# Folded DFTs and narrower pooling products in a pool/Fourier/MoE encoder block

### What does this kernel compute?

```python
u = rmsnorm(x, g_mix) @ w_in                     # 256 x 2048
u_pool = u[:, :1024]                             # 4 groups of 256 channels
u_four = u[:, 1024:]                             # 4 heads of 256 channels
p = mean of a centred window of 2/4/8/16 tokens (clipped at the ends) - u_pool
p = (p @ w_pool[g]) * pool_scale
f = real(fft2(u_four[head], axes=(tokens, channels), norm="ortho")) @ w_fourier[head]
x = x + concat(p, f) @ w_out
h2 = rmsnorm(x, g_ffn)
x = x + top1-group / top2-expert SwiGLU MoE(h2)  # 16 experts, FF 512
y = rmsnorm(x, g_final)
```

### What was edited?

Token DFT: for the Fourier half, the last step of the input projection no longer stores the two token halves of `u` but their sum and difference. Even output frequencies then need only the sum, odd ones only the difference, so each output takes one matmul with a contraction of 128. Channel DFT: from the token DFT's result DVE forms sum and difference of the two channel halves, and again each output takes one matmul. Its output channels come out as evens, then odds, and the rows of `w_fourier` are loaded in that order. The unfolding at the end works on even and odd frequencies apart. Window means: each token half is multiplied only with the 136 output tokens that it reaches. The order on TensorE becomes means 0 and 1, token DFT 0 and 1, means 2 and 3, token DFT 2 and 3. ACT copies the means out (DVE did before) and only the low half of the token DFT.

```diff
+        U_MEAN, U_AB = (0, 1, 4, 5), (2, 3, 6, 7)
+        QUART = SEQ // 4
+        REACH = SEQ // 2 + max(WINDOWS) // 2
...
-                                   (8, TC * SEQ, dft_channels.rearrange("(s p) n -> p s n", p=P)),
+                                   (8, SEQ, dft_channels.rearrange("(s p) n -> p s n", p=P)),
-                                   (11, 0, w_fourier.rearrange("g (s p) n -> p (g s) n", p=P))):
+                                   (11, 0, w_fourier.rearrange("g (p s) n -> p g (s n)", p=P))):
...
-            for h in range(HEADS):
-                if h % 2 == 0:
-                    pe.wait_ge(u_out, NB - 1 + h // 2)
-                    pe.wait_ge(u_out_act, NB - 1 + h // 2)
+            def token_dft(h):
                 for c in range(HC):
-                    for s in range(TC):
-                        col = D // 2 + h * HD + c * P
-                        last = nc.tensor.matmul(bank[h][:, c * SEQ:(c + 1) * SEQ], u[:, s, col:col + P],
-                                                slot[8][:, s * SEQ:(s + 1) * SEQ], start=s == 0, stop=s == TC - 1)
+                    col = D // 2 + h * HD + c * P
+                    for odd in range(2):
+                        dst = bank[h][:, c * SEQ:(c + 1) * SEQ].rearrange("p (a b n) -> p a b n", a=2, b=2)[:, :, odd]
+                        last = nc.tensor.matmul(dst, u[:, odd, col:col + P],
+                                                slot[8][:, odd * P:(odd + 1) * P].rearrange("p (a n) -> p a n", a=2),
+                                                start=True, stop=True)
                 last.then_inc(unit_done, 1)
-            for g in range(POOL_GROUPS):
+            def window_means(g):
                 for c in range(HC):
                     for s in range(TC):
                         col = g * HD + c * P
-                        last = nc.tensor.matmul(bank[4 + g][:, c * SEQ:(c + 1) * SEQ], u[:, s, col:col + P],
-                                                slot[9][:, (g * TC + s) * SEQ:(g * TC + s + 1) * SEQ],
-                                                start=s == 0, stop=s == TC - 1)
+                        a, b = ((0, REACH), (SEQ - REACH, SEQ))[s]
+                        last = nc.tensor.matmul(bank[4 + g][:, c * SEQ + a:c * SEQ + b], u[:, s, col:col + P],
+                                                slot[9][:, (g * TC + s) * SEQ + a:(g * TC + s) * SEQ + b],
+                                                start=s == 0, stop=s == TC - 1, skip_group_check=True)
                 last.then_inc(unit_done, 1)
+            pe.wait_ge(slot_full[9], 16)
+            for g in range(POOL_GROUPS):
+                if g == 2:
+                    pe.wait_ge(slot_full[8], 32)
+                    pe.wait_ge(folded, 1)
+                    token_dft(0)
+                    token_dft(1)
+                window_means(g)
+            pe.wait_ge(folded, 2)
+            token_dft(2)
+            token_dft(3)
             for h in range(HEADS):
-                pe.wait_ge(unit_act, h + 1)
-                for c in range(HC):
+                pe.wait_ge(unit_dve, h + 1)
+                for odd in range(2):
                     for part, (a, b) in enumerate(((0, N_COS), (N_COS, SEQ))):
-                        for s in range(HC):
-                            wcol = TC * SEQ + (part * HC + s) * HD + c * P
-                            last = nc.tensor.matmul(bank[h][:, c * SEQ + a:c * SEQ + b], slot[8][:, wcol:wcol + P],
-                                                    ab[:, h, s * SEQ + a:s * SEQ + b],
-                                                    start=s == 0, stop=s == HC - 1)
+                        wcol = SEQ + part * HD + odd * P
+                        last = nc.tensor.matmul(bank[h][:, odd * SEQ + a:odd * SEQ + b], slot[8][:, wcol:wcol + P],
+                                                ab[:, h, odd * SEQ + a:odd * SEQ + b], start=True, stop=True)
...
                 # ACT
-                nc.scalar.mul(u[:, 0, b * BLK:(b + 1) * BLK], bank[2 * (b % 2)][:, :], rinv[:, 0:1]).then_inc(u_out_act, 1)
+                if b == NB - 1:
+                    act.wait_ge(folded, 1)
+                dst = u[:, 0, b * BLK:(b + 1) * BLK] if b < NB // 2 else junk[:]
+                nc.scalar.mul(dst, bank[2 * (b % 2)][:, :], rinv[:, 0:1]).then_inc(u_out_act, 1)
...
-            for h in range(HEADS):
-                act.wait_ge(unit_done, U_AB + h + 1)
-                nc.scalar.copy(ab[:, h], bank[h][:, :]).then_inc(unit_act, 1)
+            for pair in range(2):
+                for g in (2 * pair, 2 * pair + 1):
+                    act.wait_ge(unit_done, U_MEAN[g] + 1)
+                    nc.scalar.copy(pooled[:, g], bank[4 + g][:, :]).then_inc(unit_act, 1)
+                for h in (2 * pair, 2 * pair + 1):
+                    act.wait_ge(unit_done, U_AB[h] + 1)
+                    nc.scalar.copy(ab[:, h, 0:SEQ], bank[h][:, 0:SEQ]).then_inc(low_out, 1)
...
                 # DVE, u_block
+                dve.wait_ge(u_out_act, b + 1)
+                nc.vector.scalar_tensor_tensor(out=u[:, 0, cols], in0=src[:, :], scalar=rinv[:, 1:2], in1=junk[:],
+                                               op0=ALU.mult, op1=ALU.add)
+                nc.vector.scalar_tensor_tensor(out=u[:, 1, cols], in0=src[:, :], scalar=minus[:], in1=junk[:],
+                                               op0=ALU.mult, op1=ALU.add).then_inc(folded, 1)
...
+            for h in range(HEADS):
+                dve.wait_ge(low_out, h + 1)
+                low, high = ab[:, h, 0:SEQ], bank[h][:, SEQ:2 * SEQ]
+                nc.vector.tensor_tensor(ab[:, h, SEQ:], low, high, ALU.subtract)
+                nc.vector.tensor_tensor(low, low, high, ALU.add).then_inc(unit_dve, 1)
...
-            for g in range(POOL_GROUPS):
-                dve.wait_ge(unit_done, U_MEAN + g + 1)
-                nc.vector.tensor_copy(pooled[:, g], bank[4 + g][:, :]).then_inc(unit_dve, 1)
...
-                nc.vector.tensor_tensor(to[:, :, 1:mid_k], both[:, :, 1:mid_k], both[:, :, N_COS:SEQ], ALU.subtract)
-                nc.vector.tensor_tensor(to[:, :, SEQ - 1:mid_k:-1], both[:, :, 1:mid_k], both[:, :, N_COS:SEQ],
-                                        ALU.add).then_inc(unit_dve, 1)
+                for odd in range(2):
+                    cos = both[:, :, odd * QUART + 1 - odd:(odd + 1) * QUART]
+                    sin = both[:, :, mid_k + odd * QUART + 1 - odd:mid_k + (odd + 1) * QUART]
+                    k = 2 - odd
+                    nc.vector.tensor_tensor(to[:, :, k:mid_k:2], cos, sin, ALU.subtract)
+                    last = nc.vector.tensor_tensor(to[:, :, SEQ - k:mid_k:-2], cos, sin, ALU.add)
+                last.then_inc(unit_dve, 1)
```

More of the change, by code:

```diff
@@ L95, in build @@
         rinv2 = sb("rinv2", [P, TC])
+        minus = sb("minus", [P, 1])
         sel = sb("sel", [P, TC, EXPERTS])
@@ L175, in build @@
         u_out_act = sem("u_out_act")
+        folded = sem("folded")
+        low_out = sem("low_out")
         unit_done = sem("unit_done")
@@ L223, in build @@
         HALVES = 2 * NB * NB
-        U_AB, U_MEAN, U_PQ, U_WP, U_WF, UNITS = 0, 4, 8, 12, 16, 20
+        U_MEAN, U_AB = (0, 1, 4, 5), (2, 3, 6, 7)
+        U_PQ, U_WP, U_WF, UNITS = 8, 12, 16, 20
         U_GATHER, U_PUT, U_ACT, U_SCATTER, SWAPS = 0, 4, 5, 6, 14
         N_COS = SEQ // 2 + 1
+        QUART = SEQ // 4
+        REACH = SEQ // 2 + max(WINDOWS) // 2
         ORDER = [*range(MIX_SLOTS, SLOTS - LATE_SLOTS), *range(MIX_SLOTS), *range(SLOTS - LATE_SLOTS, SLOTS)]
@@ L391, in _ @@
                             turn_x(g + 1)
-            pe.wait_ge(slot_full[8], 32)
-            for h in range(HEADS):
-                if h % 2 == 0:
-                    pe.wait_ge(u_out, NB - 1 + h // 2)
-                    pe.wait_ge(u_out_act, NB - 1 + h // 2)
+            def token_dft(h):
+                for c in range(HC):
+                    col = D // 2 + h * HD + c * P
[4 more added lines that the diff above has]
+                                                start=True, stop=True)
+                last.then_inc(unit_done, 1)
+            def window_means(g):
                 for c in range(HC):
                     for s in range(TC):
-                        col = D // 2 + h * HD + c * P
-                        last = nc.tensor.matmul(bank[h][:, c * SEQ:(c + 1) * SEQ], u[:, s, col:col + P],
-                                                slot[8][:, s * SEQ:(s + 1) * SEQ], start=s == 0, stop=s == TC - 1)
+                        col = g * HD + c * P
+                        a, b = ((0, REACH), (SEQ - REACH, SEQ))[s]
+                        last = nc.tensor.matmul(bank[4 + g][:, c * SEQ + a:c * SEQ + b], u[:, s, col:col + P],
+                                                slot[9][:, (g * TC + s) * SEQ + a:(g * TC + s) * SEQ + b],
+                                                start=s == 0, stop=s == TC - 1, skip_group_check=True)
                 last.then_inc(unit_done, 1)
@@ L406, in _ @@
```

(41 more changed lines are left out.)

### Where does the old version spend its time?

One profiled execution on the slowest core, in us unless ns is written; L12 is line 12 of the kernel. 1 busy time (PEld: TensorE's weight loads), 2 busy tenths in 40 slices (PEclk: granted clock), 3 DMA queues, 4 the chain that ended last, 5 costly groups with the idle time before them and its releaser, 6 DMA issues.

```text
span 766.3 us, 8337 instructions
## 1 busy us (share of the span) xinstructions
PE 712.6 (93%) x3316; PEld 384.7 (50%) x3316; DVE 197.2 (26%) x362; ACT 176.0 (23%) x309; POOL 11.7 (2%) x14
## 2 busy tenths in 40 slices
PE   6999999999997999998998998999899899899993
PEld 4878889887775523533442353353244335235331
DVE  2654425354456011111101301111110130121113
ACT  3563432334442201101110110120111112011004
POOL 0000000000000000000000000000000000000023
PEclk9999999999999999999999999999999999999997
DMA  8899831156958799999999999999999999999602
GB/s 293 292 357 303 288 122 56 54 168 221 357 189 312 252 368 419 410 373 412 416 373 416 416 385 385 410 417 355 418 413 356 413 413 387 403 418 400 230 0 109
DMA packets 78468, 244.79 MB, mean 319 GB/s; under 512 B 7280, under 2 KB 11248, under 8 KB 78320
## 3 DMA queue, kind: packets, MB, share of 16 engines
q1 hardware_dynamic: 77632, 243.21, 84.0%
q10 hardware_dynamic: 816, 1.31, 0.5%
HBM read 242.40 MB, written 2.10 MB: 319 GB/s over the span
## 4 chain that ended last, share of the span: by engine, by line
PE 90%; DVE 3%; ACT 3%; issue 2%; DMA 1%; SPq 0%; DVEq 0%; ACTq 0%
PE bank L533 29%; PE bank L547 16%; PE bank L516 8%; PE bank L370 8%; PE bank L558 8%; PE bank L372 7%; PE bank L371 7%; DMA slot<-in_w_in 1%; PE bank L420 1%; PE bank L430 1%; PE bank L402 1%; PE bank L439 1%; PE bank L410 1%; DVE picked L997 1%; DVE act_rows L1009 1%
## 5 line engine op out<-in xcount | busy, mean ns | idle before, releaser
L533 PE MATMUL bank<-slot,picked 128*64 128x512 f32 x1024 | 226.8, 595 | 6.6 <-DVE picked L997 6.6
L533 PEld LDWEIGHTS bank<-slot,picked 128*64 128x64 f32 x1024 | 70.8, 137 | 139.1 <-issue 133.3
L547 PE MATMUL bank<-slot,act_cols 128*64 128x512 f32 x512 | 120.1, 624 | 6.3 <-ACT act_cols L729 3.4
L813 DVE TENSOR_TENSOR w_lo<-slot,w_hi 128x1024 fp32r<-128x1024 f32 x64 | 78.3, 1225 | 106.6 <-ACT w_hi L629 106.6
L370 PE MATMUL bank<-w_hi,tr_hi 128*128 128x512 f32 x256 | 102.3, 399 | 2.4 <-DVE tr_lo L806 2.1
L372 PE MATMUL bank<-w_hi,tr_lo 128*128 128x512 f32 x256 | 100.8, 394 | 0.0
L371 PE MATMUL bank<-w_lo,tr_hi 128*128 128x512 f32 x256 | 100.4, 392 | 0.0
L629 ACT CAST w_hi<-slot 128x1024 fp32r<-128x1024 f32 x64 | 67.0, 1048 | 101.2 <-PE bank L372 94.8
L1018 DVE TENSOR_TENSOR xs<-bank,xs 128x512 f32<-128x512 f32 x64 | 44.2, 691 | 160.9 <-PE bank L558 160.9
L547 PEld LDWEIGHTS bank<-slot,act_cols 128*64 128x64 f32 x512 | 39.6, 143 | 80.7 <-issue 80.7
L516 PEld LDWEIGHTS bank<-pick,u 128*128 128x128 f32 x512 | 59.0, 192 | 20.5 <-issue 15.2
(11 more groups left out here) (123 smaller groups left out, 268.2 us busy)
## 6 DMA issues: line engine op xcount, KB each, us to landing
slot<-in_w_gate SPq DMA_DIRECT2D x64, 1024.0 KB, 14.3
slot<-in_w_up SPq DMA_DIRECT2D x64, 1024.0 KB, 15.5
slot<-in_w_down SPq DMA_DIRECT2D x64, 1024.0 KB, 9.4
slot<-in_w_out SPq DMA_DIRECT2D x16, 1024.0 KB, 5.1
slot<-in_w_in SPq DMA_DIRECT2D x15, 1024.0 KB, 11.1
xs<-in_x SPq DMA_DIRECT2D x4, 512.0 KB, 10.1
out_y<-u SPq DMA_DIRECT2D x4, 512.0 KB, 3.8
slot<-in_w_in SPq DMA_DIRECT2D x2, 512.0 KB, 8.6
```

The costliest lines, as they stand in the source:

```text
L533: last = nc.tensor.matmul(bank[which][e * CAP:(e + 1) * CAP, :], picked[:, kk, e * CAP:(e + 1) * CAP], slot[s][:, at:at + BLK], start=kk = ...
L547: last = nc.tensor.matmul(bank[2 + 2 * half + n][e * CAP:(e + 1) * CAP, :], act_cols[:, c, e * CAP:(e + 1) * CAP], slot[s][:, at:at + BLK] ...
L813: nc.vector.tensor_tensor(w_lo[:, h], slot[j % MIX_SLOTS][:, h * HALF:(h + 1) * HALF], w_hi[:, h].bitcast(f32), ALU.subtract).then_inc(lo_ ...
```

### What were the times without the change?

| quantity | value |
|---|---|
| time, median of 3 runs | 769.58 us (767.96 to 769.74) |
| span of the profiled execution | 766.3 us |
| TensorE busy | 712.6 us (93%) |
| VectorE (DVE) busy | 197.2 us (26%) |
| ScalarE (ACT) busy | 176.0 us (23%) |
| chain that ended last | PE 90%, DVE 3%, ACT 3%, issue 2%, DMA 1% |
| DMA over the span | 244.79 MB, 319 GB/s |

### Faster or slower?

Run time went down by 1.4%.

The changed kernel takes 758.99 us (758.30 to 759.59, 4 runs) beside 769.66 us of the kernel before in the same comparison: ratio 0.9858, 95% interval 0.9835 to 0.9882. The medians lie 10.67 us apart. The forecast was 759.8 us, range 757.5 to 763.0.

What follows compares the result with a forecast made beforehand. The prediction took TensorE, never waiting in the mixing stage, as the bound. Savings of 3.3 (token DFT), 3.1 (means) and 3.6 us (channel DFT) sum to 10.0, with a wait of some tenths possible: 759.8 us, 80% range 757.5 to 763.0.

Steps and rivals of the forecast that it cites:

- TensorE's chain sets the end here: Mixing stage: TensorE never waits, each step starting as the one before ends; the change acts inside these 21.08 us.
- The sizes of the three savings: Mixing stage on TensorE: token DFT saves 3.3 us, window means 3.1, channel DFT 3.6, sum 10.0.
- wait of some tenths: Channel DFT: sums and differences of heads 2 and 3 ready at about 9.4 us, wanted at 9.3 and 10.2; possible wait.
- The slope behind them: fp32 products on TensorE: 216 ns per instruction at 256 columns, 113 at 127 to 129, so about 120 at 136.
- the new work on DVE and ACT is hidden: Mixing stage: added folding and unfolding run behind TensorE's products; only the per-head sums and differences might cause a wait.
- The final unfolding: End of mixing stage: five DVE operations a head, about 1.2 us instead of 0.85, hidden behind the pool projection's 6.8 us.
- The folding of the last block of `u`: Before the token DFT: an ACT scaling and two DVE passes of about 0.75 us, hidden behind 3.7 us of TensorE work.
- the end of the stage releases the expert loads: After the mixing stage: the experts' loads are released by its end, so output projection and experts all shift with it.
- The way to slower: Mixing stage: 64-column output pieces halve TensorE's write speed (3.3 us lost), four heads wait 3 us each; 772 us, chance 0.02.

### Why was the prediction right?

**The main cause.** The change takes 10.1 us of products off TensorE in the mixing stage, between the input and the output projection, where TensorE never waits, and everything behind shifts by that. The stage fell from 34.82 to 24.70 us, and the first expert pair began 107.17 us behind the stage's end before and 107.24 after; the time fell by 10.67 us (medians 769.66 and 758.99, ratio 0.9858, interval 0.9835 to 0.9882, which is 9.1 to 12.7 us). Built up part by part, the narrow means alone took 3.20 us off the stage, the folded token DFT 3.35 more, the folded channel DFT 3.57 more, and the measured times followed: 766.65, 763.47 and 758.99 us, from about 770. The 0.55 us by which the medians fell more than the stage lie within the interval and say nothing.

**That TensorE's chain sets the end here: right.** Each step began where the one before it ended, before and after. With the narrow means alone, in the old order and with the old copies, the channel DFT began the moment the shortened means ended.

**The sizes of the three savings: right.** They were counted as instructions times an interval read from the old trace, 113 ns at 128 columns and an interpolated 120 at 136. Expected for means, token DFT and channel DFT were 3.1, 3.3 and 3.6 us, sum 10.0; put in one after the other the parts took 3.20, 3.35 and 3.57 off the stage, sum 10.12. The intervals themselves came out at 119 ns for the means and 112 for both DFTs. The forecast time lies 9.8 us below the 769.6 of the kernel before, a little less than that sum, in line with the wait of some tenths that was thought possible.

**The slope behind them does not hold for narrower products.** The 120 ns at 136 columns came from the slope between 128 and 256 columns, that is, from time that goes by columns. It holds there. With the token DFT cut into 64-column products it took 7.15 us instead of 3.58, and the whole kernel 763.36 us instead of 758.99: with weights of 128 columns 112 ns is a floor, and 128 columns just touch it. The forecast survived because it took 113 ns from a row at the very width that the change uses. By the same slope 64 columns would take about 60 ns, half of what they took.

**That the new work on DVE and ACT is hidden: right, and the feared wait did not come.** A wait of some tenths was thought possible for the last heads' sums and differences, ready about 9.4 us after the stage's start and wanted at 9.3 and 10.2. The last was ready at 8.85 us (112.84 - 103.99) and wanted at about 10.07, 1.2 us later. The pair of operations took 0.75 us a head, not 0.96: each took 0.42 instead of 0.48 us, and they overlap by 0.08 (starts at 112.09 and 112.43). With the channel DFT of the kernel before and no sums and differences, the stage took 28.27 instead of 24.70 us, which is just the channel DFT's own 7.15 instead of 3.57 us. The final unfolding took 0.88 us a head (starts at 115.65 and 116.53) where 1.2 was forecast, and all of it was done 2.5 us before the first product that reads it. The folding of the last block of `u` had more cover than the prediction gave it, 5.60 us and not 3.7, since means 2 and 3 come ahead of its users too (103.99 to 109.59).

**That the end of the stage releases the expert loads: wrong, without effect.** In the changed kernel they go out at 172.09 us, 43 us behind the stage's end, since the queue first sends `w_out`'s loads, which follow the output projection. Before, it was 184.11 us. They therefore shift along, but it would not have mattered: with the requests held back by 14.9 us, the span was 758.0 instead of 757.7 us and TensorE waited for no expert weights. Its time, 760.59 us, lies 1.6 us above that of the changed kernel, and its interval, 758.3 to 763.2, does not settle a difference of that size.

**The way to slower** (a halved write speed of the output in two pieces, and every head's sum waited for) did not happen: in two pieces 128 columns take 112 ns, as the 127 and 129 columns in one piece do, and no head was waited for. The 772 us named for it do not come out of its own terms either: 769.6 less 10.0, plus 3.3 and four times 3, are 774.9.

**The profiled spans alone would have misled.** They differ by 8.6 us: 10.12 less in the stage and 1.93 less before it, but 3.38 more in the experts. Nearly all of the last is the first expert pair, 65.9 us at a mean granted clock of 0.94 instead of 62.6 at 1.00. That does not come from the change: with only the narrow means put into the kernel before, the first pair had the same 0.94. The stage by itself is the clean measure.

### What carries over to other kernels?

Where one engine runs a stage without waits, count its instructions, take the interval per instruction from the trace at the width that the change will have, and check each added piece on the other engines against the moment when it is wanted. Halving a contraction by symmetry pays when it removes instructions (channel DFT, 64 to 32) or narrows them from 256 to 128 columns. Going narrower with full 128-column weights gains nothing: 64 columns took the 112 ns of 128. To judge whether a wait or a transfer matters, first see in the timeline that the delay put in really moves it; a wait for 10 of the 32 half products of the output projection moved nothing, since the queue stood at an earlier load until then; a wait for 20 moved the expert loads by 14.9 us.

### What did the runs show of the hardware that was not expected?

With weights of 128 columns, an fp32 instruction came every 112 ns at 64 and at 128 columns, every 112 to 113 at 127 to 129 (3.57 us / 32 in the changed kernel, 7.25 us / 64 before), and every 216 at 256; 136 columns gave 3.81 us / 32 = 119 ns. With weights and data of 64 columns each, the products going two by two to either half of the output partitions, it came every 32 ns (2.06 us / 64).

The Trainium skill, page "TensorE: Matmul & The Clock Gate", section "LDWEIGHTS (loading the stationary operand)", gives a weight load as its columns divided by 1.2, in ns; by that an estimate for 128 columns is 107 ns, and the measured floor of 112 is near it. For 64 columns the same rule gives an estimate of 53 ns, and 32 were measured, so weight loads one after another by that rule do not explain it. The same page, section "Architectural detail: the array is 16× 32×32, not 1× 128×128", says that a part of the array can compute while other parts still load weights. An overlap of the two halves of the output would fit that; no run here separates it from other causes, so the floor's link to the weight load is possible and not shown.
